# Gate rows, weight splits and tile order in the closings of a two-layer backbone, with a few moves beside them

## The diff under test

The gate coefficients are turned once for each closing into 32 rows of 128, stored to DRAM by a DMA and read back by two DMAs that repeat them over the 128 partitions; gate_f multiplies by these SBUF rows. Two sets of PSUM banks serve the output quads in turn. The first three units of the last quad are split into spare buffers (e_hi, e_lo), so the next stage's first three units are split before tile 0 is closed. The three tiles' steps are interleaved; x is updated by three instructions and squared by two per tile. Filling matmuls go from 7, 5, 1 to 0, 1, 5. The conditioning block 19 of layer 1 moves from the last MLP chunk of layer 0 into the input projection of layer 1. Low parts of the closings remain on VectorE. In attention, the products of probabilities and values alternate between the two halves at each block.

```diff
+            def store_gates(r):
+                act.wait_ge(gates_copied, r + 1)
+                act.dma_start(gate_rows[r].rearrange("g (n p) -> (g n) p", p=P), gate_t[r % 2][0:2 * DT, :]).then_inc(rows_stored, 16)
+            def spread_gates(r):
+                act.wait_ge(rows_stored, 16 * (r + 1))
+                for g in range(2):
+                    act.dma_start(gates_by[r % 2][g][:, :], gate_rows[r, g:g + 1, :].to_broadcast([P, D])).then_inc(gates_landed, 16)
+            def last_quads(r, q0):
+                for n in range(3):
+                    for j in range(4):
+                        spare = n == 2 and j < 3
+                        if not spare:
+                            act.wait_ge(unit_used, 4 * (q0 + n) + j + 1)
+                        w_high(j, q0 + n + 1, e_hi if spare else None)
...
@@ scalar: close_stage
-                for t in range(2):
+                for j in range(3):
+                    act.wait_ge(unit_used, 4 * (q - 1) + j + 1)
+                    w_high(j, q + 1)
+                square_f(r, 3, 0)
+                root_f(r, 0)
+                square_x(r, 0)
+                for t in (1, 2):
                     square_f(r, 3, t)
+                    root_x(p, t - 1)
                     root_f(r, t)
                     square_x(r, t)
-                    root_x(p, t)
-                square_f(r, 3, 2)
-                root_f(r, 2)
...
@@ vector: gate_f
-                dve.wait_ge(gate_ready, 4 * r + n + 1)
+                dve.wait_ge(gates_landed, 32 * (r + 1))
-                nc.vector.tensor_tensor(src if n < 3 else gated[:, t, :], src, ps[:, 2 * (n % 2) + group(t), :],
+                nc.vector.tensor_tensor(src if n < 3 else gated[:, t, :], src, gates_by[r % 2][group(t)][:, NC * n:NC * n + NC],
                                         ALU.mult).then_inc(gate_done, 1)
...
@@ vector: close_stage
-                for t in range(2):
+                for j in range(3):
+                    w_low(j, q)
+                add_f(r, 3, 0, before)
+                gate_f(r, 3, 0)
+                sum_squares_f(r, 0)
+                update_x(r, 0)
+                for t in (1, 2):
                     add_f(r, 3, t, before)
                     gate_f(r, 3, t)
+                    sum_squares_x(r, t - 1)
                     sum_squares_f(r, t)
+                    norm_x(p, t - 1)
                     update_x(r, t)
-                    sum_squares_x(r, t)
-                    norm_x(p, t)
...
@@ tensor
-            def gates(r, n, k):
-                if n >= 2:
-                    pe.wait_ge(gate_done, 12 * r + 3 * (n - 2) + 3)
-                for g in range(2):
-                    for i in range(4):
-                        last = nc.tensor.matmul(ps[:, 2 * (n % 2) + g, P * i:P * i + P],
-                                                coef[:, k, 4 * n + i, g:g + 1].to_broadcast([P, P]), ident[:, :], start=True, stop=True)
-                last.then_inc(gate_ready, 1)
+            def turn_gates(r, k, bank, col):
+                pe.wait_ge(coefs_ready, 2 * r + 1)
+                nc.tensor.matmul(ps[0:2 * DT, bank, col:col + P], coef[:, k, :, :].rearrange("p n g -> p (n g)"), ident[:, :],
+                                 start=True, stop=True).then_inc(gates_turned, 1)
...
-                        keep_warm(7, BANK_ADA)
-                    else:
-                        pe.wait_ge(f_added, 12 * p)
-                        keep_warm(5 if t == 1 else 1, BANK_ACC + 2)
+                        pe.wait_ge(gates_copied, p)
+                    keep_warm(FILL[t], BANK_ADA)
...
@@ tensor: mix(s), attention
-                    for e in range(2):
-                        for i, vb in enumerate(blocks):
+                    for i, vb in enumerate(blocks):
+                        for e in range(2):
                             last = nc.tensor.matmul(ps[64 * e:64 * e + 64, 3, 256:384], vt[:, vb, HD * kv:HD * kv + HD],
                                                     prob_t[:, s % 2, i, P * e:P * e + P], start=i == 0, stop=i == len(blocks) - 1)
```

More of the change, by code:

```diff
@@ L83, with half_of_quad, turn_of_quad @@
                {0: ((1, 20, 1),), 4: ()})
[L86 to L93, removed]
+def half_of_quad(layer, lo, blocks=3):
+    return {k: 2 * s + h for s in range(min(blocks, len(WIDE_BLOCKS[layer][lo]))) for h, k in enumerate(WIDE_QUADS[s])}
+def turn_of_quad(layer, lo, blocks=3):
+    return {WIDE_TURNS[s]: s for s in range(min(blocks, len(WIDE_BLOCKS[layer][lo])))}
 def wide_before(layer, lo, i, slot):
@@ L395, in _ @@
                 else:
-                    with sp.Fori(0, 2) as i:
-                        load_blocks(layer, w_in, quad(layer, Q_IN) + i * 2, CA0 * P + i * 2 * UC, None)
+                    for b in range(2):
+                        for u in range(8):
+                            load_unit(u, quad(layer, Q_IN) + 2 * b, part(w_in, layer, 512 * (u % 4), CA0 * P + 2 * b * UC + UC * (u // 4)))
+                            if u % 2 == 0:
+                                load_ada_late(b, u // 2)
                 for k, tile in enumerate((PU0, K0)):
@@ L435, in _, with load_chunk @@
                                 load_out(i, half, j)
[L437 to L444, removed]
-                                else:
-                                    load_wide(j, q, w_mlp2, layer, i * (CHUNK * P) + (lo * CHUNK * P + 2 * P * j), NC * (k - 4))
-                                if k in halves:
-                                    load_ada_wide(layer, lo, i, halves[k], j)
+                def load_chunk(lo, i, halves, first_chunk=False):
+                    for k in range(Q_CHUNK):
+                        q = i * Q_CHUNK + quad(layer, Q_MLP + k + lo * Q_CHUNK)
+                        for j in range(4):
+                            if k < 4:
+                                load_unit(j, q, part(w_mlp1, layer, 512 * j, i * (CHUNK * P) + (lo * CHUNK * P + UC * k)))
+                            else:
+                                load_wide(j, q, w_mlp2, layer, i * (CHUNK * P) + (lo * CHUNK * P + 2 * P * j), NC * (k - 4))
+                            if k in halves:
+                                if first_chunk and halves[k] == 0 and j == 0:
+                                    sp.wait_ge(gate_done, 12 * (2 * layer + 1))
+                                load_ada_wide(layer, lo, i, halves[k], j)
+                load_chunk(0, 0, half_of_quad(layer, 0), True)
+                with sp.Fori(1, 4) as i:
+                    load_chunk(0, i, half_of_quad(layer, 0))
+                with sp.Fori(0, 3) as i:
+                    load_chunk(4, i, half_of_quad(layer, 4))
+                load_chunk(4, 3, half_of_quad(layer, 4, 2))
             outs = [y_prompt[0, :, :], y_sample[0, 0:P, :], y_sample[0, P:2 * P, :]]
@@ L594, in square_x @@
             def square_x(r, t):
[L596 to L599, removed]
+                for half in range(2):
+                    a = place(2 * half)
+                    act.wait_ge(x_updated, 9 * r + 3 * t + 2 * half + 1)
+                    nc.scalar.activation(facc[:, a:a + 2, t, :], x[:, t, D // 2 * half:D // 2 * half + D // 2].rearrange("p (a b) -> p a b", b=NC),
+                                         ACT.Square, accum_out=ss_x[:, t, half:half + 1]).then_inc(x_squared, 1)
             def root_x(p, t):
@@ L622, in close_stage @@
                 p = r + 1
-                for t in range(2):
+                for j in range(3):
[5 more added lines that the diff above has]
+                for t in (1, 2):
                     square_f(r, 3, t)
+                    root_x(p, t - 1)
                     root_f(r, t)
                     square_x(r, t)
-                    root_x(p, t)
-                square_f(r, 3, 2)
-                root_f(r, 2)
                 act.wait_ge(coefs_ready, 2 * r + 2)
[L631 to L635, removed]
+                modulate(p, 0, 0, layer, k, shift)
                 root_x(p, 2)
+                modulate(p, 0, 2, layer, k, shift)
+                act.wait_ge(unit_used, 4 * q + 4)
+                w_high(3, q + 1)
                 for g in range(4):
                     norm_high(p, 0, g)
[L639 to L650, removed]
+                modulate(p, 1, 0, layer, k, shift)
+                modulate(p, 1, 2, layer, k, shift)
+                for g in range(4):
+                    norm_high(p, 1, g)
+                modulate(p, 2, 0, layer, k, shift)
+                norm_high(p, 2, 0)
+                modulate(p, 2, 2, layer, k, shift)
+                for g in range(1, 4):
+                    norm_high(p, 2, g)
             def tiles(w):
@@ L782, in _ @@
                             side_copy(i // 6, 2)
[L784 to L790, removed]
+                spread_gates(2 * layer)
+                last_quads(2 * layer, quad(layer, Q_OUT + 4))
                 close_stage(2 * layer, quad(layer, Q_OUT + 7), layer, 2, SH2)
@@ L813, in _ @@
                 up(CHUNKS - 1, q0)
```

(125 more changed lines are left out.)

161 lines of the change are left out of this document (82 added, 79 removed).

## The program it belongs to

```python
mods = jnp.split(jax.nn.silu(cvec) @ lp['w_ada'] + lp['b_ada'], 6, axis=-1)
sh1, sc1, g1, sh2, sc2, g2 = [m[:, None, :] for m in mods]
h = rms_norm(x, lp['g_pre1']) * (1.0 + sc1) + sh1
z = h @ lp['w_in']
...
mix = jnp.concatenate([attn, pool, conv], axis=-1) @ lp['w_out']
x = x + g1 * rms_norm(mix, lp['g_post1'])
h = rms_norm(x, lp['g_pre2']) * (1.0 + sc2) + sh2
f = jnp.square(jax.nn.relu(h @ lp['w_mlp1'])) @ lp['w_mlp2']
x = x + g2 * rms_norm(f, lp['g_post2'])
```

## The kernel as it stood

| | |
|---|---|
| median of 3 runs | 3294.25 us (3293.91 to 3299.91) |
| profiled execution, its own time | 3297.66 us |
| its span | 3295.9 us |
| TensorE busy (mean granted clock) | 3207.6 us, 97% (0.992) |
| VectorE busy | 2166.7 us, 66% |
| ScalarE busy | 1119.6 us, 34% |
| DMA | 566.38 MB, mean 172 GB/s |
| chain that ended last | TensorE 85%, VectorE 7%, issue 3%, ScalarE 3%, DMA 2% |
| load of x_sample, 2048 KB | 10.1 us from issue to landing |

### One profiled run, no edit

One profiled execution on the slowest core, in us unless ns is written; L12 is line 12 of the kernel. 1 busy time (PEld: TensorE's weight loads), 2 busy tenths in 40 slices (PEclk: granted clock), 3 DMA queues, 4 the chain that ended last, 5 costly groups with the idle time before them and its releaser, 6 DMA issues.

```text
span 3295.9 us, 48061 instructions
## 1 busy us (share of the span) xinstructions
PE 3207.6 (97%) x17289; PEld 2776.6 (84%) x17289; DVE 2166.7 (66%) x3119; ACT 1119.6 (34%) x1567; POOL 182.5 (6%) x211
## 2 busy tenths in 40 slices
PE   7999999999999999999999999999999999999999
PEld 2688656798898998989988986679889899898897
DVE  2366655698988989889895887566546453433335
ACT  2222333532332333323334334353233233332332
POOL 0020132000000000000000303300000000000000
PEclk9999999999999999999999999999999999999999
DMA  9866574277666766766653341225545544344342
GB/s 354 278 199 196 166 237 144 74 232 232 220 223 211 234 212 205 229 223 228 218 173 112 116 129 54 71 63 188 177 128 177 163 142 128 128 127 127 127 128 103
DMA packets 403637, 566.38 MB, mean 172 GB/s; under 512 B 17688, under 2 KB 243600, under 8 KB 403120
## 3 DMA queue, kind: packets, MB, share of 16 engines
q1 hardware_dynamic: 401216, 560.02, 52.2%
q0 software_dynamic: 1344, 4.33, 0.4%
q10 hardware_dynamic: 944, 0.32, 0.0%
HBM read 560.93 MB, written 3.67 MB: 171 GB/s over the span
## 4 chain that ended last, share of the span: by engine, by line
PE 85%; DVE 7%; issue 3%; ACT 3%; DMA 2%; SPq 0%; DVEq 0%; ACTq 0%
PE ps L1404 42%; PE ps L1412 35%; DVE ada_sums L1305 2%; DMA ada_raw<-in_w_ada_dram 1%; PE ps L1501 1%; DVE w_lo L840 1%; PE ps L1524 1%; PE ps L1710 1%; PE ps L1595 1%; PE ps L1684 1%; PE ps L1698 1%; DVE conv L1090 1%; PE ps L1433 1%; ACT facc L598 1%; ACT w_hi L558 1%
## 5 line engine op out<-in xcount | busy, mean ns | idle before, releaser
L840 DVE TENSOR_TENSOR w_lo<-raw,w_hi 128x1024 fp32r<-128x1024 f32 x672 | 826.6, 1234 | 767.8 <-ACT w_hi L558 740.8
L558 ACT ACTIVATE w_hi<-raw 128x1024 fp32r<-128x1024 f32 x672 | 711.7, 1060 | 1472.4 <-PE ps L1412 780.2
L1404 PE MATMUL ps<-h_hi,w_hi 128*128 128x384 f32 x2752 | 929.1, 338 | 7.1 <-DVE w_lo L840 6.2
L1404 PE MATMUL ps<-h_hi,w_lo 128*128 128x384 f32 x2752 | 922.4, 335 | 0.0
L1404 PE MATMUL ps<-h_lo,w_hi 128*128 128x384 f32 x2752 | 922.4, 335 | 0.0
L1412 PE MATMUL ps<-w_hi,hid_hi 128*128 128x512 f32 x1536 | 600.7, 391 | 2.6 <-DVE facc L1325 2.6
L1412 PE MATMUL ps<-w_lo,hid_hi 128*128 128x512 f32 x1536 | 598.1, 389 | 0.0
L1412 PE MATMUL ps<-w_hi,hid_lo 128*128 128x512 f32 x1536 | 598.0, 389 | 0.0
L1305 DVE SCALAR_TENSOR_TENSOR ada_sums<-ada_raw,cond,ada_sums 128x512 f32<-128x512 f32 x840 | 575.9, 749 | 0.0
L1404 PEld LDWEIGHTS ps<-h_hi,w_hi 128*128 128x128 f32 x2752 | 518.5, 188 | 22.9 <-issue 11.5
L1404 PEld LDWEIGHTS ps<-h_lo,w_hi 128*128 128x128 f32 x2752 | 518.6, 188 | 1.1
(11 more groups left out here) (201 smaller groups left out, 2094.8 us busy)
## 6 DMA issues: line engine op xcount, KB each, us to landing
raw<-in_w_mlp_dram SPq DMA_DIRECT2D x512, 512.0 KB, 4.0
ada_raw<-in_w_ada_dram SPq DMA_DIRECT2D x360, 512.0 KB, 4.6
raw<-in_w_in_dram SPq DMA_DIRECT2D x96, 512.0 KB, 4.7
raw<-in_w_out_dram SPq DMA_DIRECT2D x64, 512.0 KB, 3.8
ada_aside<-in_w_ada_dram SPq DMA_DIRECT2D x24, 512.0 KB, 10.5
out_dram<-x SPq DMA_DIRECT2D x6, 512.0 KB, 2.7
x<-in_x_sample_dram SPq DMA_DIRECT2D x1, 2048.0 KB, 10.1
pw_w<-in_w_conv_pw_dram POOLq DMA_DIRECT2D x2, 1024.0 KB, 7.8
```

Source lines behind the costliest of these rows:

```text
L558: nc.scalar.activation(w_hi[:, j % 4, :, :], raw[:, j % 4, :, :], ACT.Copy).then_inc(hi_ready, 1)
L840: nc.vector.tensor_tensor(w_lo[:, j % 4, :, :], raw[:, j % 4, :, :], w_hi[:, j % 4, :, :].bitcast(F32), ALU.subtract).then_inc(lo_ready, 1)
L1404: last = nc.tensor.matmul(ps[:, 2 * pair + t, 0:TOK], w[:, j % 4, k, P * t:P * t + P], v[:, kt + k, :], start=begin and k == 0 and i == 0, ...
```

## Measured

The edit saved 1.4% of the run time.

The changed kernel took 3249.93 us (median of 4, 3248.77 to 3250.35) against 3294.08 us before: 44.2 us less, a ratio of 0.9861 (95% interval 0.9844 to 0.9878). The profiled execution took 3250.35 us, its span is 3248.5 us.

The account below looks back on a forecast made before the run. TensorE was taken to bound nearly the whole span; savings of 26.5 + 8 + 8 = 42.5 us gave 3252 us, with a range of 3238 to 3266 us.

Parts of the forecast that it names:

- Gate rows: Four closings: a DMA repeats gates instead of TensorE before 16 output quads, 1.78 us each; four 0.5 us turns remain; saves 26.5 us.
- Order of the closings: Three closings that a new stage follows: restart about 35 us after tile 0 instead of 37.4; 2.5 us each, 8 us in all.
- splitting three weight units early: Same three closings: the splits stand on VectorE just ahead of tile 0 and delay it by about 2.4 us.
- fewer filling matmuls may lower the clock: Closings: less filling work on TensorE may lower the granted clock for a few us, within the forecast range.
- Probability-value products: Attention: alternating column halves at each block saves 0.4 us in each of 32 wide steps; 8 of those 13 us counted.
- Moved conditioning block: Input projection of layer 1: the block moved there should fit under the projection; no term in the sum.
- Slower, if the broadcast gate rows land late and hold back VectorE's splits: Closings: two 1 MB broadcasts land well after the first quad; 14 us lost in each of four, 3308 us; slower 0.02.

## Review

### Why the prediction came out near the measured time

Main cause: the change was forecast at 42.5 us less and measured at 44.2 us less, and more than half of it is TensorE's gate rows, matmuls that did nothing but repeat the gate over the partitions. The kernel before with its 16 groups of gate matmuls left out, and nothing put in their place, took 3270.06 us against 3294.45, 24.4 us less. The total was right; its steps were so in part, with errors both ways, and that they came out at nearly the same sum is in part luck.

- **Gate rows, forecast 26.5 us** (16 groups at 1.78 us are 28.5, less 2.0 for four small turns, which took 1.6). The mechanism holds: one engine does output products and gate rows one after the other, so the groups are on the chain. The size was too large for the groups alone: 24.4 us, not 28.5. What failed is the multiplication by 16: in the second closing VectorE, not TensorE, sets the pace (conditioning products ahead of tile 0), and with the groups left out the segment up to its restart gained 3.7 us of the 7.1 us. In the changed kernel a conditioning block is moved away from there, and TensorE holds the chain to 1694.85 us, 7.6 us before tile 0 is taken; before, VectorE held it for the last 30 us. That the hidden 3.4 us come free by this is likely, and no run shows it alone.
- **Order of the closings, forecast 8 us** (three times 2.5 us, rounded up). This term was too small: putting the old order back into the changed kernel cost 10.5 us. The restart comes 33.4 us after tile 0 is done (607.9 to 641.3 us), forecast 35. The 2.4 us by which splitting three weight units early was to delay tile 0 were 2.1 us. With that early split alone left out the kernel took 3251.62 us, 1.7 us more than with it: it pays its own cost and little else. The gain is the interleaving: VectorE's two steps from tile to tile take 11.0 us, 15.2 us with the old order, since the next tile's add, gate and square fill the waits between VectorE and ScalarE. That fewer filling matmuls may lower the clock was in the forecast too: from tile 0 to the restart it was 0.95, 0.95 and 1.00 in the three closings, against 1.00, 0.96 and 1.00 before.
- **Probability-value products, forecast 8 us.** Right in kind, and the least sure in size. The forecast took 0.4 us for each of 32 wide steps and counted 8 of these 13 us, as VectorE comes close behind; measured are 0.26 us a step, 8.3 in all (twelve records in 0.81 us against 1.07 us). So the two guesses, each off, nearly cancelled. With the old order of these products put back alone the segments with attention grew by 6.6 us in one trace, the median by 3.0 us. The mean of one product is unchanged (290 and 291 ns) while their busy time fell from 45.1 to 36.4 us: neighbours overlap where they belong to different halves. The Trainium skill, TensorEngine Tiling (Array Packing), Tiling Modes, states that different tiles can load weights and multiply in parallel. These rows agree.
- **Moved conditioning block, forecast as free.** This step failed, twice. It was forecast to fit under the input projection, with neither a gain nor a cost, and both are there: with the block back in its old place the stretch up to the second restart grew by 9.9 us, and the one up to the third fell by 5.7 us; the whole kernel took 3251.54 us, 1.6 us more. The cost is a turn of its sums that TensorE meets too early: it stands 3.4 us, and the granted clock is 0.59 in the 3.2 us behind, mostly 1.2 GHz in place of 2.4. With the turn one unit later the kernel took 3243.78 us, 6.2 us less than the changed kernel, and that stand was gone: the block's products do fit there, its turn did not. The Trainium skill, TensorE: Matmul & The Clock Gate, Part 1, describes the clock as held at half rate when the engine has been idle and let go by activity. This trace agrees: 0.59 just behind the stand, 0.92 in the 5 us after.
- **Slower, if the broadcast gate rows land late and hold back VectorE's splits.** It did not come about: in the first closing the two 1 MB loads were first used 10.3 and 10.5 us after issue, and landed after 5.0 and 7.9 us (medians over the closings of the mixing halves). The trace shows no wait for them. The slower one is there some 2.6 us before its use, so the margin is small.

The parts by medians (gate groups 24.4, order 10.5, products 3.0, block 1.6 us) make 39.5 of 44.2. By the segments behind the first scores the same four parts make 25.7, 13.9, 6.6 and 4.2 us, 50.4 of 47.8. One sum is 4.7 us short and the other 2.6 us over, and the starts alone scatter by 5.1 us; so no missing part is shown. Up to 3 us of the 13.9 are a lower clock outside the closings. From the third restart to the end the kernel before took 1074.1 us, the changed one 1065.6 and the kernel before without its gate groups 1065.2: about 7.3 us are the gate groups of the last closing, and some 1.6 us a granted clock of 0.66 in the 5 us behind the restart, which the traces of the other two don't have there. Not run alone were the two sets of PSUM banks and the wider instructions; for the latter, the first closing took 37.5 us with the old order and the wider instructions, 37.4 before.

### What to carry to other kernels

Matmuls that only repeat a row cost their full time wherever TensorE ends the chain; a DMA that repeats from DRAM did it here without a wait, with 10.5 us for a load that took 7.9. Before multiplying a saving by its count, look in each place at which engine ends the chain there: in one of four closings it was VectorE's queue, and half of the saving waited there. Order two engines' work so that one tile's steps fill the other's waits: that brought some 4 us in each of three closings. A moved piece of work has two ends, and its small last step on the bound engine belongs behind the work that it would otherwise wait for.

### What the runs showed of the hardware

- The same 12 records of 64-column products take 1.07 us when the three products of one half follow the three of the other and 0.81 us when the halves alternate.
- A stand of 3.4 us of TensorE cost 5.7 to 6.2 us in all: behind it the granted clock was 0.59 for 3.2 us and 0.92 for the next 5 us. In the kernel with the old order of the closings the same stand was followed by 0.50 and 0.66, and the 576 matmuls behind it took 1.2 us more.
- Time up to the first scores of attention varied from 376.7 to 381.8 us among executions of kernels that do the same work there, which alone is more than some parts of this change.
